# Spreading the residual reloads, interleaving the last pair's end and holding back the fourth step's weights in a two-layer trunk

## The diff under test

Reloads of tiles 2, 6 and 3 are issued at piece 38; tiles 4, 7 and 5 follow one at the end of each of the pieces 38, 39 and 40, each after the store of that piece's hidden units. The parts e6 and e7 of the last pair are called after f1 and f2 of piece 38, and the operand sums of piece 39 after e7. The counters of the snapshot and up buffers are set so that their rotation begins at the first buffer. The weights of the fourth down step (`n == 3`) are requested after, and wait for the landing of, the last unit load of their group (`uin3`).

```diff
@@ step_want: load(key)
-                want((n, key), b_, 0, w_, {"B22": [(1, "B12")], "B21": [(1, "B22")]}.get(key, []) if n == 1 else [], lambda: pooldma(lambda q: q.dma_start(out=b_.ap, in_=wd[layer][:, o_:o_ + w_]),
-                                                              [kreg("uin3")] if n == 1 else [], [b_.r()],
+                want((n, key), b_, 0, w_, {"B22": [(1, "B12")], "B21": [(1, "B22")]}.get(key, []) if n == 1 else [("U", 1, 3)] if n == 3 else [], lambda: pooldma(lambda q: q.dma_start(out=b_.ap, in_=wd[layer][:, o_:o_ + w_]),
+                                                              [kreg("uin3")] if n in (1, 3) else [], [b_.r()],
@@ ffn
+        def reload(t, after=()):
+            spdma(lambda q: q.dma_start(out=xs[t * DM:(t + 1) * DM], in_=xpk[:, (t - 2) * DM:(t - 1) * DM]), [kreg("xpk%d" % t)],
+                  [xs.r(t * DM, (t + 1) * DM)], f"xs{t}", 1.05, after=after)
             if p == L2B:
-                subs(p // 2 - 1, "e6 e7")
-                for t in range(2, 8):
-                    spdma(lambda q, t=t: q.dma_start(out=xs[t * DM:(t + 1) * DM], in_=xpk[:, (t - 2) * DM:(t - 1) * DM]), [kreg("xpk%d" % t)],
-                          [xs.r(t * DM, (t + 1) * DM)], f"xs{t}", 1.05)
-            if p + 1 < NFF and p != 1 and p + 1 != L2A:
+                sn_i[0], up_i[0] = len(snap) - 1, len(upb) - 1
+                for t in (2, 6, 3):
+                    reload(t)
+            if p + 1 < NFF and p != 1 and p + 1 != L2A and p != L2B:
                 tsum(p + 1)
...
-            for f in todo:
+            for i, f in enumerate(todo):
                 f()
+                if p == L2B and i < 2:
+                    subs(p // 2 - 1, ("e6", "e7")[i])
+                    if i:
+                        tsum(p + 1)
+            if p in (L2B, L2B + 1, L2B + 2):
+                reload((4, 7, 5)[p - L2B], [P.slotlast[f"h{p % 4}"]])
             load_upto(p)
```

## The computation

```python
def _swiglu(h, w_gate, w_up, w_down):
    return (jax.nn.silu(h @ w_gate) * (h @ w_up)) @ w_down

x = x + _swiglu(_rms_norm(x, ffn_norm[i]), w_gate[i], w_up[i], w_down[i])
# per core: x 1024 x 2048 f32, w_gate and w_up 2048 x 5632, w_down 5632 x 2048
```

## The kernel as it stood

| | before |
|---|---|
| time, median of 3 runs | 2516.87 us (2513.41 to 2518.69) |
| profiled execution: its own time | 2507.86 us |
| profiled execution: span of the slowest core | 2506.3 us (cores 2487.9 to 2506.3) |
| TensorE busy | 2422.6 us (97%) |
| VectorE busy | 1680.6 us (67%) |
| ScalarE busy | 939.5 us (37%) |
| load of a piece's weights, issue to landing, median of 88 | 9.7 us |
| load of a saved tile or the like on the other queue (save of `xs`), median of 12 | 6.5 us |

### Profiler output for the unedited kernel

How to read it: one execution, slowest core, us unless ns; L and a number is a source line. 1 busy time by engine, 2 the same in 40 slices (tenths; PEclk the granted TensorE clock), 3 DMA queues, 4 the chain that set the end, 5 groups by cost and what they waited for, 6 DMA issues and landing times.

```text
span 2506.3 us, 40237 instructions; the slowest of 8 cores (2487.9 to 2506.3 us)
## 1 busy us (share of the span) xinstructions
PE 2422.6 (97%) x14445; PEld 1350.4 (54%) x14487; DVE 1680.6 (67%) x2874; ACT 939.5 (37%) x1717; POOL 159.5 (6%) x248
## 2 busy tenths in 40 slices
PE   6999999989999999899999999999999999999998
PEld 3455545544566666544444764445666666444443
DVE  3882256657788888556766766338788888466567
ACT  4651256664444444320004444134444444210014
POOL 2000000000000000000000000000000000000003
PEclk9999999999999999999999999999999999999999
DMA  9978735484665566877652443627555566877454
GB/s 165 177 157 151 145 68 121 91 213 135 127 124 108 111 123 127 192 170 147 135 140 40 77 95 68 115 71 169 117 114 111 114 127 123 207 159 162 100 133 151
DMA packets 110498, 324.47 MB, mean 129 GB/s; under 512 B 8800, under 2 KB 59360, under 8 KB 92768
## 3 DMA queue, kind: packets, MB, share of 16 engines
q0 software_dynamic: 45760, 218.40, 49.8%
q1 hardware_dynamic: 64544, 103.50, 12.4%
HBM read 488.09 MB, written 48.89 MB: 214 GB/s over the span
## 4 chain that ended last, share of the span: by engine, by line
PE 85%; DMA 7%; DVE 3%; issue 3%; ACT 2%; POOL 0%; DVEq 0%; ACTq 0%; POOLq 0%; SPq 0%
PE psall L1845 20%; PE psall L1609 16%; PE psall L1660 13%; PE psall L1459 7%; PE psall L870 6%; PE psall L2288 4%; DMA units<-wgu 4%; PE psall L2194 4%; PE psall L785 3%; PE psall L2034 3%; PE psall L717 2%; PE psall L736 2%; DMA stg<-xT 2%; PE psall L1351 1%; DMA ring<-wo 1%
## 5 line engine op out<-in xcount | busy, mean ns | idle before, releaser
L1252 DVE TENSOR_TENSOR xs<-psall,xs 128x512 f32<-128x512 f32 x360 | 244.6, 688 | 237.8 <-PE psall L1845 152.2
L1845 PE MATMUL psall<-b_B,units 128*128 128x512 f16 x1408 | 314.7, 379 | 3.8 <-DMA units<-hid 3.0
L1845 PE MATMUL psall<-b_T,units 128*128 128x512 f16 x1056 | 238.5, 380 | 0.4 <-DVE xs L1252 0.4
L1845 PEld LDWEIGHTS psall<-b_B,units 128*128 128x128 f16 x1408 | 137.4, 98 | 169.7 <-issue 5.9
L1845 PEld LDWEIGHTS psall<-b_T,units 128*128 128x128 f16 x1056 | 103.4, 98 | 125.8 <-issue 3.5
L1860 ACT COPY psall<-psall 128x512 f32<-128x512 f32 x40 | 22.8, 571 | 391.8 <-PE psall L1845 374.7
L1650 ACT COPY snaps<-psall 128x512 f32<-128x512 f32 x204 | 119.4, 586 | 130.2 <-PE psall L1660 103.4
L1660 PE MATMUL psall<-Sq,t2p 128*128 128x512 f16 x544 | 128.5, 379 | 0.0
L1660 PE MATMUL psall<-Sq,t0p 128*128 128x512 f16 x544 | 128.5, 379 | 0.0
L1660 PE MATMUL psall<-Sq,units 128*128 128x512 f16 x544 | 128.5, 379 | 0.0
L1609 PE MATMUL psall<-hTq,units 128*128 128x256 f16 x816 | 117.1, 273 | 0.0
(11 more groups left out here) (330 smaller groups left out, 4727.7 us busy)
## 6 DMA issues: line engine op xcount, KB each, us to landing
units<-wgu POOLq DMA_DIRECT2D x88, 1024.0 KB, 9.7
ring<-w POOLq DMA_DIRECT2D x40, 1024.0 KB, 9.1
b_B<-wd POOLq DMA_DIRECT2D x32, 896.0 KB, 9.8
hid<-fs SPq DMA_DIRECT2D x88, 256.0 KB, 4.0
b_B<-wd POOLq DMA_DIRECT2D x16, 1024.0 KB, 11.3
units<-hid SPq DMA_DIRECT2D x16, 896.0 KB, 6.8
ring<-wo POOLq DMA_DIRECT2D x12, 1024.0 KB, 10.1
xpk<-xs SPq DMA_DIRECT2D x12, 1024.0 KB, 6.5
```

The lines of the kernel that those rows point to most:

```text
L1252: dve(lambda v: v.tensor_tensor(out=xa, in0=bank(b), in1=xa, op=ALU.add), [PB(b), xr], [xr], 512)
L1845: pe([(lambda t, k=k: t.matmul(bank(b), f(u, k), w[k * 512:(k + 1) * 512], start=(first and k == 0), stop=(last and k == hG - 1), skip_gro ...
```

## On the chip

The kernel now needs 0.58% less time.

| | before | after |
|---|---|---|
| time, median of 5 runs each | 2516.19 us | 2503.48 us |
| ratio after to before, with 95% interval | | 0.9942 (0.9925 to 0.996) |
| the same kernels on a second chip | 2513.93 us | 2499.17 us, ratio 0.9938 (0.9914 to 0.9962) |
| profiled execution: its own time | 2507.86 us | 2504.19 us |
| profiled execution: span of the slowest core | 2506.3 us (core 2) | 2502.6 us (core 3) |

The change made the kernel faster by 0.6%. Executions in which one die ran at a lower clock (one of the five after) are left out of every ratio here but not of the medians of five, and a median called "of undisturbed runs" also leaves out those in which one core's mean granted clock lay under 0.985.

What follows compares the result with a forecast made beforehand. TensorE, busy 97% of the span, was taken as the bound. Terms of 7.3 + 1.4, 3.6 + 2 and 3.0 + about 1 us sum to 18.3, cut to about 15: 2502 us, between 2493 and 2514.

Steps and rivals of the forecast that it cites:

- The waits for weights: Between paired pieces and down projection: TensorE's snapshot waits and slow matmuls go, 7.3 + 1.4 us first layer, 3.6 + 2 second.
- The weights' time: A later piece's weights, 28.42 us against a median of 9.7, would arrive about 11 us sooner with three fewer reloads.
- The wait for units: TensorE's 3.0 us wait for hidden units goes, one competing weight load removed, with about 1 us of slow matmuls.
- The end parts e6 and e7 among the next products: Moving the two end parts among the next products leaves TensorE's work as it is; given nothing.
- Some of it will come back: Of 18.3 us, some returns as shorter waits because VectorE still stands behind the loads; about 15 us taken.
- The way to end slower: Late reloads meet next pieces' and first down step's loads, fourth step's weights arrive late; two new waits, about 2524 us.

## Afterwards

### Why the prediction was right, and where its sum was off

The forecast was 2502 us with a range of 2493 to 2514; the measured median is 2503.48.

**The main cause.** The gain is that of two parts, and the second is worth more when the first is there. All times of stages here are means of the slower core of each two neighbours; these four cores set the time. Issuing three of the six residual reloads later takes out TensorE's waits in the single pieces 38 to 43: that stage falls from 83.5 to 75.1 us in the first layer and from 79.6 to 75.1 in the second, 12.9 us in all. With the reloads alone moved, most of it was given back: the pieces were 11.5 us shorter, and the down steps behind them grew by 5.2 us in the first layer and 3.4 in the second. That kernel took 0.9996 of the time before (0.9958 to 1.0033), and 5.3 us less by the medians of undisturbed runs. Holding the fourth down step's weights back until the third step's units have landed removes the second of these losses and the old wait in that place: the second layer's down steps take 266.7 us with it, 274.7 without it when the reloads are spread, and 270.8 before. Together: 12.9 us less in the pieces, 4.1 less in the second layer's down steps, 4.6 more in the first layer's, which makes 12.4 us; the medians differ by 12.7. Neither part is the whole of it: by the medians of undisturbed runs, on a third chip, 7.8 us of gain were left with all six reloads put back at piece 38, and 6.5 with the hold taken out.

**The waits for weights, foretold at 8.7 us in the first layer (a wait of 7.3 and 1.4 of slow products) and 5.6 in the second.** Right in mechanism and nearly in size. The core that the forecast was read from had 84.1 and 81.6 us in the single pieces before, and every core has 75.1 after, so 9.0 and 6.5 us for it. Putting all six reloads back at piece 38, with the rest of the change kept, brought the stage back to 82.2 and 80.4 us on the slower cores, and VectorE's wait for the weights, which holds TensorE up, back to 12.68 us from 5.52.

**The weights' time, foretold to fall by 11 us.** This was mis-sized. I shared the excess of 18.7 us of this load over the median evenly over five reloads, 3.7 us each, and took three away; the load went from 28.42 us to 21.2 on the slowest core of either kernel, about 7 us sooner. With the three late reloads left out of the kernel altogether it took 20.2 us from issue to landing, against 21.3 with them and 27.3 before (means of the slower cores, first layer). So three reloads cost 7.1 us, 2.4 each, and 10.5 us of excess stay without them; which transfers those belong to, no run separates. The error did no harm: TensorE's wait of 7.3 us went, because VectorE may be some microseconds late before TensorE stops. Before, 12.55 us of VectorE's wait cost TensorE 7.32, so 5.2 us were free; with the end parts interleaved and all reloads at piece 38, 12.68 cost 4.86, so 7.8 were free, and VectorE's wait is now 5.52.

**The wait for units, foretold at 4 us with its slow products.** Right in size, 4.1 us, but the words "one competing weight load" were wrong: three of the four weight loads of the fourth step went ahead of the units, and all three are held. And this term and the one of the pieces were added as if they were independent. They are not: the same wait, 2.96 us before, was 6.00 us on the slowest core when the reloads were spread and nothing was held, so without the hold the spread would have given 3.9 us back there.

**The end parts e6 and e7 among the next products, foretold at nothing.** Slightly wrong. With the reloads spread, this interleaving takes the first layer's pieces from 76.5 to 75.1 us, 1.4 us: with the reloads alone moved TensorE waited 1.1 to 1.8 us on four cores for a later piece's weights. Without the spread it takes them from 84.4 to 82.2. In the second layer the spread alone is already at 75.1 us. The order of the sums and the buffer counters came and went with the end parts in every run, so which of the three does it is not shown.

**"Some of it will come back": 18.3 us cut to 15.** Something comes back, and about as much, 4.6 us (3.9 in the second chip's trace) against 3.3; but I put it on VectorE standing behind the loads of the pieces, and it comes back elsewhere, so that the size came out was luck. It comes back in the first layer's down steps in two places. At 2.8 us into them TensorE waits for sums of the units, up to 1.4 us on three cores, since VectorE gets the first step's weights later; and near 200 us into them it waits 1.2 to 2.8 us on five cores, because VectorE, whose additions it needs, stands behind a load of units for the fifth step. The rows of the slowest core (start, duration; idle before and its releaser):

```profile
1107.06 0.63 DVE L1810 TENSOR_TENSOR b_T<-b_B,b_T 128x896 f16<-128x896 f16 x1 [4.77 <-DMA b_B<-wd]
...
1317.04 0.63 DVE L1774 TENSOR_TENSOR units<-units 128x896 f16<-128x896 f16 x1 [4.14 <-DMA units<-hid]
...
1318.41 1.93 PE L1845 MATMUL psall<-b_T,units 128*128 128x512 f16 x7 [2.78 <-DVE xs L1252]
```

The cause is not settled. It comes with the spread: 279.3 to 280.6 us in the five profiled executions that have it, 275.4 to 276.3 in the three without. It is not the hold, since it is 280.2 without one. It is not the traffic of the three late reloads, since it is 280.4 with them left out. And an earlier end of the pieces does not make it by itself: with all reloads at piece 38 and the rest of the change kept, the four faster cores had their pieces done in 75.1 us and still took 275.3 to 275.4 us for these down steps. That cores now meet their neighbours' transfers there was only argued.

**The way to end slower, by late weights and two new waits, at 2524 us.** The figure does not follow from its terms: 10.9 plus 3.0 us of new waits make 2516 us on the forecast of 2502 and 2531 on the 2516.87 of before. The fourth step's weights did not arrive too late: no core of the whole change waits where that step starts. The late reloads were to meet the loads of the first down step; a wait is there, but it stays without them.

### What to carry to other kernels

A transfer that is needed late should not be queued in one block with transfers that are needed early; read for each wait which loads were issued around the one waited for, and move those that have time. Then look at the next place where loads and products meet: here the wait for units in the second layer's down steps grew from 3.0 to 5.5 us when only the reloads had been moved. The hold alone gave 4.5 us and the spread alone 5.3 by the medians of undisturbed runs, each with an interval of its ratio that holds 1; the whole change gave 0.6%, 12.7 us. Where the ratio of a single part does not decide, the durations of stages on every core can still tell the parts apart.

### What the runs showed of the hardware that I had not expected

In each profiled execution one core of each pair of neighbours (0 and 1, 2 and 3, 4 and 5, 6 and 7) was slower than the other by 6 to 19 us, and not always the same one. The spans of before, and then of after (span, mean granted clock):

```profile
core 0: 2503.7 us, clock 0.993
core 1: 2488.7 us, clock 0.995
core 2: 2506.3 us, clock 0.992
core 3: 2487.9 us, clock 0.995
core 4: 2491.1 us, clock 0.994
core 5: 2505.4 us, clock 0.992
core 6: 2505.6 us, clock 0.992
core 7: 2490.3 us, clock 0.995
```

```profile
core 0: 2490.1 us, clock 0.993
core 1: 2497.4 us, clock 0.993
core 2: 2496.5 us, clock 0.991
core 3: 2502.6 us, clock 0.994
core 4: 2497.3 us, clock 0.994
core 5: 2489.7 us, clock 0.993
core 6: 2485.6 us, clock 0.994
core 7: 2494.9 us, clock 0.995
```

Before, 0, 2, 5 and 6 are the slower ones, by 14.3 to 18.4 us; after, 1, 3, 4 and 7, by 6.1 to 9.3. Before the change 6.8 us of the difference were in the first layer's pieces (83.5 on the slower against 76.7 on the faster cores) and 4.0 in the second layer's (79.6 against 75.6): the waits for weights were for the most part those of one core in two. The Trainium skill states in "HBM Reference", section "Specifications (TRN2)", that the two cores of a pair share the bandwidth of one memory domain; the pattern in pairs agrees with that, but no run here shows that the memory is what they share. Reading only the slowest core, as the page does, made the waits look like those of every core.
